# RMSNorm moved into the preceding projection passes, and the attention bias added by TensorE

## The chip, the cores and the metric

The kernel runs on the 8 cores of one Trainium2 chip, one program on all of them, without exchange between cores. A core works on 1,024 tokens of one of the four sequences: even cores on the first half, odd cores on the second. The metric is the device time of the slowest core, in microseconds (us).

## What is computed

One layer of a streaming encoder, d_model 2048, 2,048 tokens in each sequence:

```
def rms_norm(x, g):
    y = xf * lax.rsqrt(jnp.mean(xf * xf, axis=-1, keepdims=True) + EPS)
    return (y * g).astype(x.dtype)
def swiglu(x, w_gu, w_down):
    a, b = jnp.split(x @ w_gu, 2, axis=-1)
    return (jax.nn.silu(a) * b) @ w_down
...
h = h + 0.5 * swiglu(rms_norm(h, g_ffn1), w_ffn1_gu, w_ffn1_down)        # D_FF 5632
u = rms_norm(h, g_mix)
z = u @ w_in                                  # q, k, v of 8 heads A and 8 heads B, and forget gates
o_a = chunked_relpos_attention(...)           # 576-key band, s = q k^T * scale + bias(distance), softmax
o_b = forgetting_attention(...)               # causal, s = q k^T * scale + F[t] - F[s], softmax
h = h + concat(o_a, o_b) @ w_out
h = h + 0.5 * swiglu(rms_norm(h, g_ffn2), w_ffn2_gu, w_ffn2_down)
h = h + sigmoid(rms_norm(h, g_ple) @ w_ple_gate) * (p @ w_ple_proj)
return rms_norm(h, g_final)
```

## The kernel before

The residual `H` (8 tiles of 128 tokens x 2048, f32) and its normalized transpose `xnT` (bf16) stay in SBUF. Weights are read from HBM in f32 and cast to bf16 by DMAs on the POOL queue; all other DMAs are on the SP queue. A core needs keys and values of the tokens before its own, so it computes the first half of the layer twice: for `x_prev`, then for `x_own`.

The stages, in order, with the lines that issue them: `load_H(x_prev)` (L477), `ffn` (L478), `norm_to_xnT(1)` and `inproj(0)`; `load_H(x_own)` (L482), `ffn`, `norm_to_xnT(1)` and `inproj(1)`; some small preparation; attention; the output projection (L699); `ffn(2)` (L703); `norm_to_xnT(3)`; the gate (L747 to L761); `norm_stats` and the output.

- **A norm** (`norm_stats` L248, `norm_to_xnT` L266). ScalarE (ACT) squares the eight tiles with a running sum (L253), one Sqrt for all (L256), VectorE (DVE) takes the reciprocal (L259), then a barrier: every engine waits for all others and for all DMAs. SP loads the gain, 1 MB, into `gbc`. Then for each tile DVE scales `H` into one of two buffers `xn` (L276), TensorE (PE) makes 16 transposes (L282) into PSUM banks 6 and 7, and ACT copies both banks to `xnT` (L285). A barrier ends it. There are seven runs of the stats, and six of the transposes.
- **An FFN** makes 11 passes. A pass computes four 128-column blocks of silu(a)*b (L351, L356, L361, L364), then `rowproj_pass` (L290) multiplies them with 512 rows of the down projection: for each of 8 token tiles and 4 column groups four matmuls (L295) into one of two banks, and a DVE instruction (L300) that adds the bank to `H`. The first weights, `load_gu(0)`, are asked for behind the norm's barrier. A barrier ends the FFN.
- **The input projection** asks for its weights `win` behind the norm's barrier, and matmuls into four banks (L419, L435); results go to HBM. A barrier ends it.
- **Attention** goes through 16 heads; a head of kind A has 16 units (128 keys x 512 queries, 8 for each of two query groups), a head of kind B 28. A unit is a q k matmul (L606) into one of four banks, for B further matmuls into the same bank (L613, L617); an Exp on ACT to `PT`; two matmuls with `PT` (L645 for the output, L648 for the denominator). The q k matmuls run three units ahead. For A, DVE first adds the bias tile `bm` to the scaled scores into `stmp` (L627), and Exp reads `stmp` (L631); for B, Exp reads PSUM (L637). At the end of a query group DVE takes a reciprocal of the denominators (L654) and multiplies (L656). At the first unit of a head, `ensure_head` (L663) issues the loads of the next one on SP: q, k, k, v, v, and for A the eight tiles of `bm` (2 MB), to which POOL adds the mask (L669).
- **The gate** first loads eight tiles of p one after the other through one buffer, each with a cast (L720) and two transposes (L722). Then for each of four column blocks and 8 token tiles: 16 and 2 matmuls (L747, L752), a Sigmoid (L755), and two DVE instructions (L758, L761) that add to `H`.

Each engine runs its instructions in the order in which the program issues them, and waits at the first one that isn't ready.

## Time and profile before

| | |
|---|---|
| time of the two runs | 5215.25 and 5282.48 us, median 5248.86 us |
| profiled execution | 4755.94 us, span of its slowest core 4754.3 us |
| spans of the eight cores | 4726.0 to 4754.3 us |
| TensorE clock granted, mean of the cores | 0.935 to 0.939 |
| busy: PE, DVE, ACT, POOL | 4086.5, 1455.2, 684.4, 283.0 us |

The rows below come from one profiled execution, on its slowest core, in microseconds from the start of the span. PE counts as busy from a matmul's issue to its modelled end, so overlapping matmuls of 0.38 us each can start every 0.22 us. The profiled execution is 493 us shorter than the median of the two runs.

### The profile page before, as it was taken

The page shows a single profiled execution, that of the slowest core. Times are in us where ns is not written, and L with a number is a line of the kernel's source. Part 1 is how long each engine was busy: PE and PEld are TensorE (multiplying, and loading weights), DVE is VectorE, ACT ScalarE, POOL GpSimd, SP SyncE. Part 2 cuts the span into 40 slices and gives each one's busy share as a digit, 9 for nine tenths or more (in the row PEclk, how much of TensorE's full clock was granted, in tenths as well). Part 3 has the DMA queues.
Part 4 walks back from the last instruction along what each step waited for, and adds up shares of the span by engine and source line. Part 5 has one row for each costly group of instructions (what it writes and reads, how often), then busy time and mean ns, then how long its engine had stood idle before and what let it go on. Part 6 is the DMA issues. An engine that isn't in the chain of part 4 may idle for free.

```text
span 4754.3 us, 51997 instructions; the slowest of 8 cores (4726.0 to 4754.3 us)
## 1 busy us (share of the span) xinstructions
PE 4086.5 (86%) x18872; PEld 1766.2 (37%) x18872; DVE 1455.2 (31%) x1906; ACT 684.4 (14%) x969; POOL 283.0 (6%) x213
## 2 busy tenths in 40 slices
PE   3999999995968999999958994598969999999765
PEld 2434434432433443443424442144333443443332
DVE  1242242231013223223230113643623223224233
ACT  3000000003021000000030002375030000000122
POOL 0000000000000000000000002300000000000000
PEclk8999999997978999999989996799979999999877
DMA  7664664624547355355306544423155355355043
GB/s 137 74 85 56 74 84 57 74 30 76 109 117 107 54 71 89 54 73 87 54 14 116 110 90 136 117 56 69 36 80 89 54 74 87 54 75 85 9 69 100
DMA packets 420007, 365.97 MB, mean 77 GB/s; under 512 B 45232, under 2 KB 375216, under 8 KB 415792
## 3 DMA queue, kind: packets, MB, share of 16 engines
q0 software_dynamic: 346736, 267.47, 40.3%
q1 hardware_dynamic: 73024, 95.18, 6.4%
q8 instruction: 158, 2.59, 0.2%
q14 instruction: 89, 0.73, 0.1%
HBM read 600.71 MB, written 29.36 MB: 133 GB/s over the span
## 4 chain that ended last, share of the span: by engine, by line
PE 79%; DVE 8%; DMA 5%; issue 3%; ACT 3%; SPq 1%; DVEq 0%; POOL 0%; ACTq 0%; POOLq 0%
PE pf L356 19%; PE pf L351 19%; PE pf L295 19%; PE pf L419 7%; PE pf L435 5%; DVE H_u L300 4%; PE pf L747 2%; PE pf L645 2%; PE pf L648 2%; ACT sq_u L253 2%; PE pf L606 2%; DVE xn_u L276 1%; DVE rden_u L654 1%; DMA win_u<-w_in 1%; PE pf L613 1%
## 5 line engine op out<-in xcount | busy, mean ns | idle before, releaser
L295 PE MATMUL pf<-wd_u,aT_u 128*128 128x512 bf16 x4224 | 1019.9, 378 | 90.1 <-DVE aT_u L364 36.1
L351 PE MATMUL pf<-xnT_u,wgu_u 128*128 128x512 bf16 x4224 | 960.4, 381 | 46.9 <-DMA wgu_u<-w1gu 33.0
L356 PE MATMUL pf<-xnT_u,wgu_u 128*128 128x512 bf16 x4224 | 957.5, 380 | 5.3 <-DMA wgu_u<-w1gu 5.2
L300 DVE SCALAR_TENSOR_TENSOR H_u<-pf,H_u 128x512 f32<-128x512 f32 x1184 | 818.9, 692 | 436.0 <-PE pf L295 393.2
L364 DVE TENSOR_TENSOR aT_u<-pf,sg_u 128x512 bf16<-128x512 f32 x264 | 182.6, 692 | 1713.2 <-PE pf L356 1713.2
L295 PEld LDWEIGHTS pf<-wd_u,aT_u 128*128 128x128 bf16 x4224 | 348.2, 96 | 761.8 <-issue 501.0
L351 PEld LDWEIGHTS pf<-xnT_u,wgu_u 128*128 128x128 bf16 x4224 | 414.4, 98 | 549.5 <-issue 55.2
L356 PEld LDWEIGHTS pf<-xnT_u,wgu_u 128*128 128x128 bf16 x4224 | 413.7, 98 | 506.5 <-issue 10.3
L361 ACT ACTIVATE sg_u<-pf 128x512 f32<-128x512 f32 x264 | 157.6, 597 | 2660.5 <-PE pf L351 2660.4
L419 PE MATMUL pf<-xnT_u,win_u 128*128 128x512 bf16 x1536 | 336.0, 382 | 50.7 <-DMA win_u<-w_in 50.7
L282 PE MATMUL pf<-ident_u,xn_u 128*128 128x128 bf16 x768 | 77.9, 267 | 224.8 <-DVE xn_u L276 216.3
L419 PEld LDWEIGHTS pf<-xnT_u,win_u 128*128 128x128 bf16 x1536 | 151.0, 98 | 234.8 <-issue 56.3
L435 PE MATMUL pf<-win_u,xnT_u 128*128 128x512 bf16 x1024 | 221.7, 379 | 0.0
L126 POOL DMA_DIRECT2D wgu_u<-w1gu x88 | 100.8, 1147 | 1838.0 <-PE pf L351 1541.8
L282 PEld LDWEIGHTS pf<-ident_u,xn_u 128*128 128x128 bf16 x768 | 61.7, 120 | 241.7 <-issue 241.5
L253 ACT ACTIVATE sq_u<-H_u 128x2048 bf16<-128x2048 f32 x56 | 106.9, 1909 | 309.6 <-DVE H_u L300 266.3
L654 DVE RECIPROCAL rden_u<-pf 128x512 f32<-128x512 f32 x32 | 107.5, 3358 | 137.4 <-PE pf L648 137.4
L295 PE MATMUL pf<-wo_u,xnT_u 128*128 128x512 bf16 x512 | 123.4, 383 | 27.5 <-DMA wo_u<-w_out 18.5
L435 PEld LDWEIGHTS pf<-win_u,xnT_u 128*128 128x128 bf16 x1024 | 100.2, 98 | 120.8
L648 PE MATMUL pf<-PT_u,ones_bf_u 128*128 128x512 bf16 (+1 forms) x352 | 144.3, 410 | 0.0
L246 DVE CAST zst_u<-pf 128x512 bf16<-128x512 f32 x48 | 33.2, 692 | 358.5 <-PE pf L419 358.5
L276 DVE SCALAR_TENSOR_TENSOR xn_u<-H_u,rstd_u,gbc_u 128x2048 bf16<-128x2048 f32 x48 | 110.1, 2348 | 32.9 <-DMA gbc_u<-gains 32.2
(90 smaller groups left out, 1660.4 us busy)
## 6 DMA issues: line engine op xcount, KB each, us to landing
wgu_u<-w1gu POOLq DMA_DIRECT2D x88, 1024.0 KB, 13.9
wd_u<-w1d POOLq DMA_DIRECT2D x22, 2048.0 KB, 27.6
...
```

Source lines behind the costliest of these rows:

```text
L253: k.op(k.act, lambda t=t: nc.scalar.activation(out=sq[:], in_=H[:, t, :], func=AF.Square, accum_out=ss[:, t:t + 1]), reads=[tH[t]], writes ...
L276: k.op(k.dve, lambda t=t, s=s: nc.vector.scalar_tensor_tensor(out=xn[s][:], in0=H[:, t, :], scalar=rstd[:, t:t + 1], in1=gbc[:], op0=ALU.m ...
L295: k.op(k.pe, lambda t=t, cg=cg, jl=jl, bank=bank: nc.tensor.matmul(pf[bank][:, :], lhsT=act_aps[jl][:, t * 128:(t + 1) * 128], rhs=wd_slot ...
L300: k.op(k.dve, lambda t=t, cg=cg, bank=bank: nc.vector.scalar_tensor_tensor(out=H[:, t, cg * 512:(cg + 1) * 512], in0=pf[bank][:, :], scala ...
L351: k.op(k.pe, lambda c=c, s=s, jj=jj, tg=tg, bg=bg: nc.tensor.matmul(pf[bg][:, :], lhsT=wgu[s][:, c, jj * 128:(jj + 1) * 128], rhs=xnT[:, c ...
L356: k.op(k.pe, lambda c=c, s=s, jj=jj, tg=tg, bu=bu: nc.tensor.matmul(pf[bu][:, :], lhsT=wgu[s][:, c, 256 + jj * 128:256 + (jj + 1) * 128], ...
L361: k.op(k.act, lambda bg=bg, ss_=ss_: nc.scalar.activation(out=sg[ss_][:], in_=pf[bg][:, :], func=AF.Silu), reads=[tpf[bg]], writes=[t_sg[s ...
L364: k.op(k.dve, lambda bu=bu, ss_=ss_, asl=asl, jl=jl, tg=tg: nc.vector.tensor_tensor(out=aT[asl][:, jl, tg * 512:(tg + 1) * 512], in0=pf[bu ...
L419: k.op(k.pe, lambda c=c, s=s, hh=hh, tg=tg, bank=bank: nc.tensor.matmul(pf[bank][:, :], lhsT=win[s][:, c, hh * 128:(hh + 1) * 128], rhs=xn ...
L435: k.op(k.pe, lambda c=c, s=s, t=t, bank=bank: nc.tensor.matmul(pf[bank][:, :], lhsT=xnT[:, c, t * 128:(t + 1) * 128], rhs=win[s][:, c, :], ...
L648: k.op(k.pe, lambda: nc.tensor.matmul(pf[pd_][:, c0 * 128:512], lhsT=ones_bf[:], rhs=PT[pt][:, c0 * 128:512], start=u["first"], stop=u["la ...
L654: k.op(k.dve, lambda: nc.vector.reciprocal(out=rden[r_][:], in_=pf[pd_][:, :]), reads=[tpf[pd_]], writes=[t_rden[r_]])
```

## The change

The standalone norms are replaced by three functions. `norm_part1(t)` does the statistics of one tile (Square, Sqrt, reciprocal) and scales it into `xn`; `norm_part2(t)` does its transposes and copies; `norm_all()` runs them over all tiles with part 2 two tiles behind part 1. `norm_all` is used for the two norms of the raw inputs. The four other transposed norms are issued inside the last `rowproj_pass` of the stage before: after the four column groups of tile t come part 2 of tile t-2 and part 1 of tile t. The final norm is issued inside the last column block of the gate, tile by tile, with its output DMA. Gains are loaded ahead, into one buffer. `load_H(x_own)` moves ahead of `inproj(0)`. The buffers of the norms are now allocated for the whole kernel, so no barrier stands between a norm of a raw input and the first weight loads behind it.

In attention of kind A, DVE turns the loaded bias (`bmf`, one buffer instead of two) into bf16 with mask and scaling (`bmb`, two buffers), PE adds it to the scores by a matmul with the identity, and Exp reads PSUM. POOL's mask addition goes away.

```diff
-        def norm_stats(): ...
-        def norm_to_xnT(gi): ...
+        def norm_stats_tile(t, junk_ap, junk_t):
+            k.op(k.act, lambda: nc.scalar.activation(out=junk_ap, in_=H[:, t, :], func=AF.Square,
+                                                     accum_out=ss[:, t:t + 1]),
+                 reads=[tH[t]], writes=[junk_t, t_sst[t]])
+            k.op(k.act, lambda: nc.scalar.activation(out=rstd[:, t:t + 1], in_=ss[:, t:t + 1], func=AF.Sqrt,
+                                                     scale=1.0 / D, bias=EPS_AP[:, 0:1]),
+                 reads=[t_sst[t], t_eps], writes=[t_rst[t]])
+            k.op(k.dve, lambda: nc.vector.reciprocal(out=rstd[:, t:t + 1], in_=rstd[:, t:t + 1]),
+                 reads=[t_rst[t]], writes=[t_rst[t]])
+        def norm_part1(t):
+            s = t % 2
+            norm_stats_tile(t, xn[s][:], t_xn[s])
+            k.op(k.dve, lambda: nc.vector.scalar_tensor_tensor(
+                out=xn[s][:], in0=H[:, t, :], scalar=rstd[:, t:t + 1], in1=gbc[:],
+                op0=ALU.mult, op1=ALU.mult), reads=[tH[t], t_rst[t], t_g], writes=[t_xn[s]])
+        def norm_part2(t):
+            s = t % 2
+            for half in range(2):
+                for c in range(8):
+                    cc = half * 8 + c
+                    k.op(k.pe, ... nc.tensor.transpose(out=pb[half][:, c, :], in_=xn[s][...], identity=ident[:]),
+                        reads=[t_xn[s], t_id], writes=[tpb[half]], inc=(c == 7))
+                k.op(k.act, lambda half=half: nc.scalar.copy(
+                    out=xnT[:, half * 8:(half + 1) * 8, t * 128:(t + 1) * 128], in_=pb[half]),
+                    reads=[tpb[half]], writes=[tX[t]])
+        def norm_all():
+            for t in range(NT):
+                if t >= 2:
+                    norm_part2(t - 2)
+                norm_part1(t)
+            norm_part2(NT - 2)
+            norm_part2(NT - 1)
...  (rowproj_pass, behind the four column groups of tile t)
+                if with_norm:
+                    if t >= 2:
+                        norm_part2(t - 2)
+                    norm_part1(t)
+            if with_norm:
+                norm_part2(NT - 2)
+                norm_part2(NT - 1)
...  (ffn)
+                    if pi == NP - 2:
+                        load_gain(next_gain)
...
         load_H(x_prev)
-        ffn(0, w1gu, w1d)
-        norm_to_xnT(1)
+        load_gain(0)
+        norm_all()
+        ffn(w1gu, w1d, 1)
+        load_H(x_own)
         inproj(0)
-        load_H(x_own)
-        ffn(0, w1gu, w1d)
-        norm_to_xnT(1)
+        load_gain(0)
+        norm_all()
+        ffn(w1gu, w1d, 1)
         inproj(1)
...  (emit_qk, kind A)
+                    k.op(k.pe, lambda: nc.tensor.matmul(
+                        pf[sc][:, :], lhsT=ident[:], rhs=bmb[s][:, di, :], start=False, stop=True),
+                        reads=[t_id, t_bmb[s]], writes=[tpf[sc]], inc=True)
...  (emit_soft, kind A)
-                    k.op(k.dve, ... out=stmp[sm][:], in0=pf[sc][:, :], scalar=SCALE, in1=bm[s][:, di, :], ...
-                    k.op(k.act, ... out=PT[pt][:], in_=stmp[sm][:], func=AF.Exp, bias=bias_ap),
+                    k.op(k.act, lambda: nc.scalar.activation(out=PT[pt][:], in_=pf[sc][:, :], func=AF.Exp,
+                                                             scale=SCALE, bias=bias_ap),
...  (ensure_head, behind load_head)
-                        k.op(k.pool, lambda: nc.gpsimd.tensor_tensor(out=bm[s_][:], in0=bm[s_][:], in1=amask[:], ...
+                        k.op(k.dve, lambda: nc.vector.scalar_tensor_tensor(
+                            out=bmb[s_][:], in0=bmf[:], scalar=1.0 / SCALE, in1=amask[:], op0=ALU.mult, op1=ALU.add),
+                            reads=t_bmf + [t_am], writes=[t_bmb[s_]])
...  (output projection: load_gain(2) ahead, with_norm in the last of 4 passes; ahead of the gate's p tiles:)
+            load_gain(4)
...  (gate, behind the two DVE instructions of a tile)
+                    if cb == 3:
+                        so = t % 2
+                        norm_stats_tile(t, xn[so][:], t_xn[so])
+                        k.op(k.dve, ... out=ob[so][:], in0=H[:, t, :], scalar=rstd[:, t:t + 1], in1=gbc[:], ...
+                        k.dma(k.sp, out[t * 128:(t + 1) * 128, :], ob[so][:], T("out"), ...
```

## Rows read from the trace of the kernel before

**Rows 1.** The page: span, and busy time of each engine.

```profile
span 4754.3 us, 51997 instructions; the slowest of 8 cores (4726.0 to 4754.3 us)
PE 4086.5 (86%) x18872; PEld 1766.2 (37%) x18872; DVE 1455.2 (31%) x1906; ACT 684.4 (14%) x969; POOL 283.0 (6%) x213
```

**Rows 2.** Windows: stretch, length, busy PE PEld DVE ACT POOL, granted clock, DMA share, GB/s.

```profile
1068.00:1115.00 47.00, 12.01 (x128) 9.69 (x128) 18.75 (x10) 33.70 (x34) 0.00 (x0) 0.65 0.07 23
1115.00:1139.00 24.00, 0.00 (x0) 0.00 (x0) 0.00 (x0) 0.00 (x0) 3.44 (x3) 0.50 0.90 114
1385.00:1413.00 28.00, 0.00 (x0) 0.00 (x0) 0.17 (x1) 14.01 (x14) 0.00 (x0) 0.50 0.85 300
4538.00:4572.00 34.00, 2.60 (x14) 0.95 (x14) 2.41 (x8) 2.61 (x7) 2.29 (x3) 0.50 0.95 166
```

**Rows 3.** Groups by line: busy us, mean ns of one, idle before and its releaser.

```profile
L300 DVE SCALAR_TENSOR_TENSOR H_u<-pf,H_u 128x512 f32<-128x512 f32 x1184 | 818.9, 692 | 436.0 <-PE pf L295 393.2 <-DVE H_u L300 25.7
L276 DVE SCALAR_TENSOR_TENSOR xn_u<-H_u,rstd_u,gbc_u 128x2048 bf16<-128x2048 f32 x48 | 110.1, 2348 | 32.9 <-DMA gbc_u<-gains 32.2
L253 ACT ACTIVATE sq_u<-H_u 128x2048 bf16<-128x2048 f32 x56 | 106.9, 1909 | 309.6 <-DVE H_u L300 266.3 <-DMA H_u<-x_own 30.1 <-DMA H_u<-x_prev 7.7
L285 ACT COPY xnT_u<-pf 128x1024 bf16<-128x1024 bf16 x96 | 96.5, 1012 | 67.9 <-PE pf L282 62.3
L256 ACT ACT_TABLE_LOAD x6 | 7.7, 1283 | 0.5
L755 ACT ACTIVATE gs_u<-pf 128x512 f32<-128x512 f32 x32 | 19.1, 597 | 100.8 <-PE pf L747 97.2 <-PE pf L752 3.6
```

**Rows 4.** Timeline (start, length, engine, instruction): last pass of the first FFN, norm behind.

```profile
1034.95 19.05 PE L295 MATMUL pf<-wd_u,aT_u 128*128 128x512 bf16 x76 [1.08 <-DVE aT_u L364]
...
1067.62 0.69 DVE L300 SCALAR_TENSOR_TENSOR H_u<-pf,H_u 128x512 f32<-128x512 f32 x1 [0.31 <-PE pf L295]
...
1115.04 1.16 POOL L126 DMA_DIRECT2D wf_u<-w_in  x1 [167.60 <-ACT xnT_u L285]
```

**Rows 5.** Timeline: last Square and reciprocal of a norm; first transposes and copies of another.

```profile
32.95 1.91 ACT L253 ACTIVATE sq_u<-H_u 128x2048 bf16<-128x2048 f32 x1 [0.44 <-DMA H_u<-x_prev]
...
35.51 0.20 DVE L259 RECIPROCAL rstd_u<-rstd_u 128x8 f32<-128x8 f32 x1 [33.30 <-ACT rstd_u L256]
...
1095.18 1.87 PE L282 MATMUL pf<-ident_u,xn_u 128*128 128x128 bf16 x16 [27.73 <-DVE xn_u L276]
1096.28 2.11 ACT L285 COPY xnT_u<-pf 128x1024 bf16<-128x1024 bf16 x2 [8.94 <-PE pf L282]
```

**Rows 6.** Timeline of attention, heads of kind A.

```profile
2908.47 2.48 DVE L627 SCALAR_TENSOR_TENSOR stmp_u<-pf,bm_u 128x512 f32<-128x512 f32 x4 [29.17 <-POOL bm_u L669]
...
2931.62 0.33 SPq L126 DMA_DIRECT2D qT_u<-s_qT  x1
...
2937.46 0.59 PE L645 MATMUL pf<-PT_u,vp_u 128*128 128x512 bf16 x1 [5.71 <-ACT PT_u L631]
...
2942.43 0.38 PE L645 MATMUL pf<-PT_u,vo_u 128*128 128x512 bf16 x1
...
2945.76 8.84 POOL L669 TENSOR_TENSOR bm_u<-bm_u,amask_s_u 128x4096 f32<-128x4096 f32 x1 [27.59 <-DMA bm_u<-rb_toep]
...
3123.22 3.36 DVE L654 RECIPROCAL rden_u<-pf 128x512 f32<-128x512 f32 x1 [2.19 <-PE pf L648]
```

**Rows 7.** Timeline: the starts of the two first FFNs.

```profile
42.32 18.39 DVE L276 SCALAR_TENSOR_TENSOR xn_u<-H_u,rstd_u,gbc_u 128x2048 bf16<-128x2048 f32 x8 [6.61 <-DMA gbc_u<-gains]
...
96.25 3.62 PE L351 MATMUL pf<-xnT_u,wgu_u 128*128 128x512 bf16 x16
...
1422.66 18.49 DVE L276 SCALAR_TENSOR_TENSOR xn_u<-H_u,rstd_u,gbc_u 128x2048 bf16<-128x2048 f32 x8 [5.42 <-DMA gbc_u<-gains]
...
1468.01 2.32 PE L351 MATMUL pf<-xnT_u,wgu_u 128*128 128x512 bf16 x10
```

**Rows 8.** Timeline: first matmuls of the gate's last column block.

```profile
4668.03 3.62 PE L747 MATMUL pf<-wg_u,xnT_u 128*128 128x512 bf16 x16
```

More of the change, by code:

```diff
@@ L246, in copy_on @@
             return k.op(k.dve, lambda: nc.vector.tensor_copy(out=out_ap, in_=in_ap), reads=reads, writes=writes)
-        def norm_stats():
-            with ExitStack() as s2:
-                sq = s2.enter_context(nc.sbuf_tensor(uq("sq"), [128, D], BF16))
-                t_sq = T("sq")
-                for t in range(NT):
-                    k.op(k.act, lambda t=t: nc.scalar.activation(out=sq[:], in_=H[:, t, :], func=AF.Square,
-                                                                 accum_out=ss[:, t:t + 1]),
-                         reads=[tH[t]], writes=[t_sq, t_ss])
-                k.op(k.act, lambda: nc.scalar.activation(out=rstd[:], in_=ss[:], func=AF.Sqrt,
-                                                         scale=1.0 / D, bias=EPS_AP[:, 0:1]),
-                     reads=[t_ss, t_eps], writes=[t_rstd])
-                k.op(k.dve, lambda: nc.vector.reciprocal(out=rstd[:], in_=rstd[:]), reads=[t_rstd], writes=[t_rstd])
-                k.barrier()
         EPS_AP = sb("eps_ap", [128, 1], F32)
@@ L290, in rowproj_pass, with load_gain @@
-        def rowproj_pass(wd_slot, t_wd, act_aps, act_tiles, nrow, scale, pbase):
+        xn = [sb(f"xn{i}", [128, D], BF16) for i in range(2)]
+        t_xn = [T(f"xn{i}") for i in range(2)]
+        gbc = sb("gbc", [128, D], F32)
+        t_g = T("gbc")
+        t_sst = [T(f"ss{t}") for t in range(NT)]
+        t_rst = [T(f"rstd{t}") for t in range(NT)]
+        def load_gain(gi):
+            k.dma(k.sp, gbc[:], gains[gi], t_g)
+        def norm_stats_tile(t, junk_ap, junk_t):
[7 more added lines that the diff above has]
+                 reads=[t_rst[t]], writes=[t_rst[t]])
@@ L533, in build @@
             t_hd = [[T(f"hd{i}_{j}") for j in range(5)] for i in range(2)]
-            bm = [sbt(f"bm{i}", [128, 8, 512], F32) for i in range(2)]
-            t_bm = [[T(f"bm{i}_{j}") for j in range(8)] for i in range(2)]
+            bmf = sbt("bmf", [128, 8, 512], F32)
+            t_bmf = [T(f"bmf{j}") for j in range(8)]
+            bmb = [sbt(f"bmb{i}", [128, 8, 512], BF16) for i in range(2)]
+            t_bmb = [T(f"bmb{i}") for i in range(2)]
             amask = sbt("amask_s", [128, 8, 512], F32)
@@ L541, in build @@
             NST = 3
-            stmp = [sbt(f"stmp{i}", [128, 512], F32) for i in range(NST)]
-            t_stmp = [T(f"stmp{i}") for i in range(NST)]
             rden = [sbt(f"rden{i}", [128, 512], F32) for i in range(2)]
@@ L562, in load_head @@
                         for di in range(8):
-                            k.dma(k.sp, bm[s][:, di, :], rb_toep[h, di], t_bm[s][di])
+                            k.dma(k.sp, bmf[:, di, :], rb_toep[h, di], t_bmf[di])
             NSC = 4
@@ L601, in emit_qk @@
                 extra = []
+                if u["kind"] == "A":
+                    extra.append("bias")
                 if u["kind"] == "B":
@@ L695, in build @@
             load_o(0)
+            load_gain(2)
             for pi in range(4):
@@ L698, in build @@
                     load_o(pi + 1)
-                rowproj_pass(wo[pi % 2], t_wo[pi % 2], [oT[:, pi * 4 + jl, :] for jl in range(4)], list(tX),
-                             4, 1.0, 4)
+                rowproj_pass(wo[pi % 2], t_wo[pi % 2], [oT[:, pi * 4 + jl, :] for jl in range(4)],
+                             lambda t: [tX[t]], 4, 1.0, 4, with_norm=(pi == 3))
             k.barrier()
-        ffn(2, w2gu, w2d)
-        norm_to_xnT(3)
+        ffn(w2gu, w2d, 3)
         with ExitStack() as s2:
@@ L717, in build @@
             t_gs = [T(f"gs{i}") for i in range(2)]
+            ob = [s2.enter_context(nc.sbuf_tensor(uq(f"ob{i}"), [128, D], F32)) for i in range(2)]
+            t_ob = [T(f"ob{i}") for i in range(2)]
+            load_gain(4)
             for t in range(NT):
@@ L800, in _host_constants @@
         rel = d // 64 + qq - kk
-        am[di] = np.where((rel >= 0) & (rel <= 8), 0.0, NEG)
+        am[di] = np.where((rel >= 0) & (rel <= 8), 0.0, NEG / SCALE)
     sel8 = np.zeros((128, 8, 128), np.float32)
```

69 lines of the change are left out of this document (15 added, 54 removed).

## The prediction, written before the change was timed

> **What bounds the kernel now.** I read the busy line first: PE 4086.5 of 4754.3 us [rows 1]. The FFN, projection and gate matmuls run back to back at full clock: 16 in 3.62 us [rows 7], less 0.38 for the last one's length [rows 6], is 0.216 us each. The change leaves these matmuls alone, so it works on the rest, some 670 us. The windows show where that lies [rows 2]: a norm (1068 to 1115) in which PE works 12.0 of 47 us, a wait for weights (1115 to 1139), a load of `H` (1385 to 1413), a wait for p tiles (4538 to 4572). The timeline shows the rest. In kind A, PE stands still 5.71 us when DVE takes its reciprocal [rows 6], and the eight heads run from 2908.5 to 3123.2 = 214.7 us, 26.8 a head.
>
> The question for each part: does the standing time go, or does another engine's queue put it back?
>
> **The four norms inside a projection pass (term +76, between +38 and +83).** Before, from the first matmul of the last pass to the request for the next weights: 1115.04 - 1034.95 = 80.1 us [rows 4], of which the pass, with DVE's last add, is 33.4, or 4.1 a tile.
>
> After, follow tile t through the queues. Behind its last matmul PE has the transposes of t-2, ACT has the two copies of t-2 ahead of the Square of t, and DVE has the reciprocal and the scaling of t ahead of all adds of t+1. So DVE waits for ACT, ACT for PE, and PE, with only two banks for its sums, for DVE's adds: it gets through the first two column groups of t+1 and stops. That is a ring, and its steps add up:
>
> - transposes to the first copy 1.10, two copies 2.11, Square to the end of the reciprocal 35.71 - 32.95 = 2.76 [rows 5]
> - scaling 2.35, first add of t+1 0.69 [rows 3]
> - eight matmuls of the last two column groups, and three hops between engines, at an estimated 0.1 each.
>
> After a stop of 5.71 us the first twelve intervals between matmuls take 2942.43 - 2937.46 = 4.97 us, 0.41 each [rows 6]: the 1.2 GHz level; the 0.38 us matmul that follows is at 2.4. In the ring PE stops for 4 to 6 us in every tile, which is nearest to this row, so I take 0.41: eight are 3.3 us. The ring is 1.10 + 2.11 + 2.76 + 2.35 + 0.69 + 3.3 + 0.3 = 12.6 us a tile. At 0.216 it is 11.0.
>
> The Trainium skill, "TensorE: Matmul & The Clock Gate", section HAM oscillation, says that a loop which lets PE idle between its bursts comes back to the slow clock in each round. By that rule a tile takes the 12.6, without it the 11.0; [rows 6] agree with the rule.
>
> The pass: first tile 4.1; to the second no copies stand in the way but a table load of 1.28 does [rows 3], 11.6; to the third 10.3; five rings 63; then the last tile's transposes of t-2, copies, Square, scaling, its own transposes and copies, 11.8. Sum 100.8, against 80.1: **+20.7**. At full clock 89.6, +9.5. I take +19, four times: +76. DVE's work alone would be 4.1 + 0.2 + 2.35 = 6.6 us a tile; that is not what sets the pace.
>
> **The norm of `x_prev` (-4, between -22 and +8).** `load_gain` is now behind 8 MB of `H` on SP, and the first weights on POOL no longer wait for a barrier. `norm_all` can scale nothing before the gain is in, and `xn` also takes the Square's unused output, so tile t+2 waits for the transposes of t. Per tile ACT has two copies, a Square and a Sqrt, 2.11 + 2.1 + 0.4 = 4.6 us. From the gain's landing: 2.35 + 1.10 + 2.11 = 5.6 to the end of tile 0, plus 7 x 4.6 = 37.8 to the end of tile 7. Before, the gain was in at 42.32 and the second token group, which needs tile 7, began at 96.25 [rows 7]. The last `H` tile landed at 32.95 [rows 5]; a gain behind it at the same rate, an eighth of 28 us, is in at 36.5, and the group begins at 74. If the 12 MB of weights take half of the DMA engines, both take twice as long, and it begins at 104. I put it at 92.
>
> **The norm of `x_own` (-36, between -40 and -32).** `H` is loaded already, and weights travel while the norm runs. The gain is asked for at 1385.8 and takes 5.4 us (32.2 over six waits, [rows 3]), up to 9 beside weights. So tile 7 is done at 1391 to 1395 plus 37.8, about 1431, where the second token group began at 1468.01 [rows 7].
>
> **What that load now collides with (+18, between 0 and +22).** The load of `x_own` is issued at the same moment as the weights of `inproj(0)`. Before, PE waited 24 us for these at a DMA share of 0.90; the `H` load took 28 us at 0.85 [rows 2]. That is 21.6 and 23.8 us of all engines, 45.4 together. If they share evenly, the weights come some 20 us later. I take 18. Nothing else waits on `H` there.
>
> **Attention, kind A (-43, between -58 and -18).** DVE's bias work (L627) leaves the units; a unit is now four matmuls, 0.86 us, beside an Exp of about 0.7. Sixteen units are 14 us instead of 26.8. But the cast of the next head's bias now stands in DVE's queue, and behind it the reciprocals of the running head; PE has the first bias matmul of the next head ahead of the last three units of this one. The loads go out when a head is done: q at 2931.62, all of the bias in at 2945.76, 14.1 us [rows 6]. The cast, 128 x 4096 on DVE, is not in the trace; twice the 128 x 2048 row is 4.7 us [rows 3], bounds 2.4 (a faster mode) and 8.84 (POOL's add). The release comes at 14.1 + 4.7 + 0.1 = 18.9 us, when PE has stood since about 13. Then 11 matmuls finish the head: 4.6 us cold, 2.4 warm, and 0.3 until SP sees it: 23.8 or 21.6 a head. The reciprocal behind the cast, 3.36 + 0.69, ends while these run. Six such heads are 143, the first an estimated 19 (the next bias, in the same buffer, waits only for the first cast), the last, with no bias behind it, 14: 176 against 214.7. The start is 4 us earlier, as the cast replaces POOL's 8.84. That makes -43; with warm matmuls and a first head of 17, -58; with a cast of 8.84, six heads are 4.1 longer each, -18.
>
> **The gate's start (+7, between +2 and +10).** SP now has the 1 MB gain ahead of the eight p tiles, whose chain is the 34 us in which PE waits [rows 2]. Alone 5.4 us; beside weights at a DMA share of 0.95 more.
>
> **The last norm (-11, between -13 and -8).** In the last column block a tile now goes Sigmoid, two DVE instructions, Square, Sqrt, reciprocal, scaling, and the two DVE instructions of the next tile queue behind that scaling. Sigmoid and Sqrt displace each other's table. From one tile to the next: 0.69 + 0.69 + 2.1 + 1.28 + 0.3 + 0.2 + 2.35 + 0.55 of hops = 8.2 us; the table load and Sigmoid (0.6, [rows 3]) on the way back are shorter than scaling. The first starts about 4672.5 (4668.03 + 3.9 + 0.6, [rows 8]), the eighth is scaled at 4738, and 1 MB goes out in about 5: 4743 against 4754.3.
>
> The Trainium skill, "ScalarE: Activation LUTs", section What ACT_TABLE_LOAD costs, adds a drain of 1380 ns to each load. By that rule this term would be 0 and the sum +18; the 0.5 us of idle time ahead of six loads [rows 3] speaks against it.
>
> **Sum.** -4 + 76 + 18 - 36 - 43 + 7 - 11 = **+7 us**; all low ends together give -93, all high ends +65. The profiled execution goes from 4755.9 to about 4763. The two runs have a median 493 us above it. The terms are waits, not full-clock matmuls, so I carry them over as microseconds: 5249 + 7 = **5256 us**. What the norms no longer cost in one place, DVE's and ACT's queues charge in another.
>
> **Rivals.** About 2%, 105 us, is what a measurement of this kernel can tell from no change.
>
> - *PE stays warm.* The ring keeps PE at 2.4 GHz: four passes 38 us shorter, heads 11 us: 5207. For it: later matmuls of the same burst run at 2.4 GHz. Against: the first twelve don't [rows 6]. Chance 0.15, within 2%.
> - *The norms vanish behind the matmuls.* DVE alone sets the pace at 6.6 us a tile: 8 x 6.6 + 11.8 = 64.6, 15.5 less than before, four times -62 instead of +76: 5118. It is faster by 2% once a tile takes under 8.6 us. For it: ACT and DVE are idle most of the pass. Against: the order of DVE's queue, which puts the reciprocal of t ahead of the adds of t+1. Chance 0.09.
> - *Slower: ACT reloads its table in every tile of the four passes.* Copy, Square and Sqrt would take turns: two loads of 1.28 x 8 tiles x 4 = +82: 5338; it passes 2% from 1.6 us a load on, or a ring of 16 us. Against: only six loads for seven Sqrts [rows 3], none at a Square or Copy behind one. Chance 0.08.
>
> The forecast itself has 0.62; 0.06 is left for contention and spread I haven't seen, on both sides. Faster: 0.09 and 0.02 of that, 0.11. Slower: half of the table case and the rest, 0.09. Within 2%: 0.80. The range for 8 in 10 goes from 5165 (nearly all low ends) to 5320 (all high ends), which also takes in most of the 34 us by which the two runs lie off their median.
>
> **What would show it.** Right: passes of 95 to 104 us from the first matmul to the next weight request, with DVE idle before the reciprocal for ACT, and tiles 12 to 13 us apart; `win` later than 35 us after its request; heads of 21 to 24 us in which DVE's cast waits for `rb_toep` and PE for the cast. Wrong: tiles under 9 us apart, table loads inside the passes, bias in well before 14 us, or a first FFN that begins before 80.

## The result and the profile after

The changed kernel takes 4907.84 us in the median of 14 runs (4768.35 to 5125.39), the kernel before 4858.45 us in the median of 12 (4750.65 to 5420.37). In many executions of either kernel the cores of one die, or of both, run at a lower granted clock and take some per cent longer, and by their times both runs shown ahead of the prediction were such ones, so everything below compares executions and cores where that is not seen. There the ratio of after to before is 1.0032, with a 95% interval of 1.0019 to 1.0046: the change made the kernel some 15 us slower, which is less than the 2% that count as a difference.

So the relative forecast, +7 us, lay near (+15), while the time on record, 5256 us, and its range, 5165 to 5320, were wrong: the runs compared are 4751 to 4759 us before and 4768 to 4772 after, and the median of all 14 runs, 4907.84, lies outside the range too.

Core 5 of the profiled execution (span 4766.1 us, granted clock 0.942) is read against core 5 of before, 4754.3 us [rows 1]. First the windows, with the columns of [rows 2]: the fused pass with its norm, the wait for the in-projection's weights, the norm of `x_own`, the gate's start.

```profile
1068.00:1115.00 47.00, 24.82 (x136) 12.54 (x136) 20.16 (x23) 16.62 (x20) 0.00 (x0) 0.78 0.00 1
1123.00:1171.00 48.00, 0.00 (x0) 0.00 (x0) 0.00 (x0) 0.00 (x0) 3.44 (x3) 0.50 1.01 231
1424.00:1467.00 43.00, 22.72 (x157) 16.37 (x158) 19.87 (x15) 31.06 (x39) 0.70 (x1) 0.55 1.16 145
4556.00:4598.00 42.00, 2.60 (x14) 0.95 (x14) 2.35 (x8) 2.61 (x7) 3.72 (x4) 0.50 0.94 163
```

The wait for the weights is 48 us now and not 24, at a transfer share of 1.01 and twice the bytes per second. Next the groups by line, as in [rows 3]:

```profile
L308 DVE SCALAR_TENSOR_TENSOR H_u<-pf,H_u 128x512 f32<-128x512 f32 x1184 | 819.0, 692 | 472.1 <-PE pf L303 431.1 <-DVE H_u L308 22.2
L262 ACT ACTIVATE xn_u<-H_u 128x2048 bf16<-128x2048 f32 x56 | 107.1, 1913 | 224.0 <-DVE H_u L308 188.7 <-DVE H_u L784 18.2 <-issue 17.1
L689 DVE SCALAR_TENSOR_TENSOR bmb_u<-bmf_u,amask_s_u 128x4096 bf16<-128x4096 f32 x8 | 35.4, 4426 | 88.3 <-DMA bmf_u<-rb_toep 88.3
L265 ACT ACT_TABLE_LOAD x13 | 16.7, 1283 | 1.0
L778 ACT ACT_TABLE_LOAD x8 | 10.3, 1283 | 5.3 <-PE pf L770 5.2
```

Adds and Squares are as many and as long as before. What is new are the bias casts, which wait 88.3 us for their data, and 13 table loads for Sqrt: eight of them, and seven of the eight of Sigmoid, lie in the gate's last block.

One tile of a fused pass, in order of time (start, length, engine and line, in brackets the idle time before and its releaser):

```profile
1046.33 3.50 PE L303 MATMUL pf<-wd_u,aT_u 128*128 128x512 bf16 x8 [4.80 <-DVE H_u L308]
...
1049.66 1.06 PE L283 MATMUL pf<-ident_u,xn_u 128*128 128x128 bf16 x16
...
1050.37 2.11 ACT L286 COPY xnT_u<-pf 128x1024 bf16<-128x1024 bf16 x2 [7.51 <-PE pf L283]
...
1050.56 1.89 PE L303 MATMUL pf<-wd_u,aT_u 128*128 128x512 bf16 x8
1052.38 1.91 ACT L262 ACTIVATE xn_u<-H_u 128x2048 bf16<-128x2048 f32 x1
...
1054.87 0.16 DVE L268 RECIPROCAL rstd_u<-rstd_u 128x1 f32<-128x1 f32 x1 [4.18 <-ACT rstd_u L265]
1055.15 2.35 DVE L274 SCALAR_TENSOR_TENSOR xn_u<-H_u,rstd_u,gbc_u 128x2048 bf16<-128x2048 f32 x1
1057.42 1.48 DVE L308 SCALAR_TENSOR_TENSOR H_u<-pf,H_u 128x512 f32<-128x512 f32 x2
...
1058.25 3.57 PE L303 MATMUL pf<-wd_u,aT_u 128*128 128x512 bf16 x8 [5.80 <-DVE H_u L308]
```

This is the ring of the prediction. PE stands still for 5.80 us until DVE has added; DVE had waited 4.18 us for ACT's Sqrt, and ACT had first to copy the transposes that came behind PE's matmuls. The first matmuls after the stop take 0.4 us each, the 1.2 GHz level (granted clock 0.50 from 1058.25 to 1061.6). From the end of one stop to the next it is 11.92 us here, and 12.0 on the mean of five tiles (1046.33 to 1106.36), a stretch whose window shows a granted clock of 0.79:

```profile
1046.00:1106.00 60.00, 31.61 (x160) 15.21 (x160) 25.94 (x31) 21.13 (x25) 0.00 (x0) 0.79 0.00 0
```

The four other places. The start, where the first scaling waits for the gain, the eighth tile is copied and the two token groups begin:

```profile
16.67 0.16 DVE L268 RECIPROCAL rstd_u<-rstd_u 128x1 f32<-128x1 f32 x1 [14.48 <-ACT rstd_u L265]
42.97 2.35 DVE L274 SCALAR_TENSOR_TENSOR xn_u<-H_u,rstd_u,gbc_u 128x2048 bf16<-128x2048 f32 x1 [26.14 <-DMA gbc_u<-gains]
...
76.51 2.11 ACT L286 COPY xnT_u<-pf 128x1024 bf16<-128x1024 bf16 x2 [2.07 <-PE pf L283]
...
77.07 5.18 PE L365 MATMUL pf<-xnT_u,wgu_u 128*128 128x512 bf16 x16
...
85.55 3.62 PE L365 MATMUL pf<-xnT_u,wgu_u 128*128 128x512 bf16 x16
```

The request for weights behind the pass and the first matmul that has them:

```profile
1123.24 1.16 POOL L126 DMA_DIRECT2D wf_u<-w_in  x1 [186.58 <-issue]
...
1171.41 43.81 PE L435 MATMUL pf<-xnT_u,win_u 128*128 128x512 bf16 x192 [51.27 <-DMA win_u<-w_in]
```

Two windows of that wait:

```profile
1130.00:1140.00 10.00, 0.00 (x0) 0.00 (x0) 0.00 (x0) 0.00 (x0) 0.00 (x0) 0.50 1.02 294
1150.00:1160.00 10.00, 0.00 (x0) 0.00 (x0) 0.00 (x0) 0.00 (x0) 0.00 (x0) 0.50 1.12 170
```

The core first moves 294 GB/s, about what the load of `H` had alone, 300 [rows 2], and 170 later: as far as the rates tell, `x_own` went nearly whole ahead of the weights.

Attention, two heads with a bias: DVE's cast waits for the bias, PE for the cast.

```profile
2934.82 4.43 DVE L689 SCALAR_TENSOR_TENSOR bmb_u<-bmf_u,amask_s_u 128x4096 bf16<-128x4096 f32 x1 [9.32 <-DMA bmf_u<-rb_toep]
...
2957.08 4.42 DVE L689 SCALAR_TENSOR_TENSOR bmb_u<-bmf_u,amask_s_u 128x4096 bf16<-128x4096 f32 x1 [9.71 <-DMA bmf_u<-rb_toep]
...
2961.65 0.58 PE L632 MATMUL pf<-bmb_u,ident_u 128*128 128x512 bf16 x1 [7.02 <-DVE bmb_u L689]
```

The last block of the gate, one tile:

```profile
4699.97 1.91 ACT L262 ACTIVATE xn_u<-H_u 128x2048 bf16<-128x2048 f32 x1 [1.68 <-DVE H_u L784]
...
4702.05 1.28 ACT L265 ACT_TABLE_LOAD   x1
4703.35 0.30 ACT L265 ACTIVATE rstd_u<-ss_u,eps_ap_u 128x1 f32<-128x1 f32 x1
4703.66 1.28 ACT L778 ACT_TABLE_LOAD   x1
...
4704.09 2.35 DVE L790 SCALAR_TENSOR_TENSOR ob_u<-H_u,rstd_u,gbc_u 128x2048 f32<-128x2048 f32 x1 [0.18 <-DVE rstd_u L268]
```

Laid end to end, the stages of core 5 give the whole difference of 11.8 us:

| Stage (core 5, us) | before | after | measured | predicted |
|---|---|---|---|---|
| start to the second token group (norm of `x_prev`) | 96.25 | 85.55 | -10.7 | -4 [-22, +8] |
| four passes with their norms | 80.1, 80.4, 180.1, 80.0 | 99.4, 98.8, 199.3, 98.3 | +75.2 | +76 [+38, +83] |
| request for `win` to its first matmul | 24.3 | 48.2 | +23.9 | +18 [0, +22] |
| norm of `x_own` to the second token group | 82.2 | 49.3 | -33.0 | -36 [-40, -32] |
| attention, heads with a bias | 243.8 | 194.6 | -49.2 | -43 [-58, -18] |
| first output weights | 13.1 | 19.4 | +6.3 | none |
| gate's start | 36.2 | 42.6 | +6.4 | +7 [+2, +10] |
| gate's last block and end | 86.3 | 72.2 | -14.0 | -11 [-13, -8] |
| everything else, none over 2.0 | | | +6.9 | 0 |

(A pass is counted from its first matmul to the next request for weights; the third number is all four passes of the output projection, of which the last is fused.)

### The profile page after: what moved, and what is told of

Its sections match the earlier page's. It is cut to its first block, busy times and chain, and to the rows that moved or that the text cites. A ratio compares the mean times of both kernels' runs of the same rounds, so it can differ in the third digit from the quotient of the medians.

```text
span 4870.7 us, 51617 instructions; the slowest of 8 cores (4752.4 to 4870.7 us)
## 1 busy us (share of the span) xinstructions
PE 4241.3 (87%) x19000; PEld 1824.6 (37%) x19000; DVE 1413.9 (29%) x1835; ACT 712.6 (15%) x1032; POOL 212.3 (4%) x205
## 4 chain that ended last, share of the span: by engine, by line
PE 79%; DVE 5%; issue 5%; DMA 5%; ACT 4%; SPq 1%; DVEq 0%; POOL 0%; ACTq 0%; POOLq 0%
PE pf L303 20%; PE pf L370 20%; PE pf L365 20%; PE pf L435 7%; PE pf L451 5%; DVE H_u L308 3%; ACT xn_u L262 2%; PE pf L770 2%; DMA win_u<-w_in 1%; SPq L126 1%; PE pf L665 1%; PE pf L668 1%; PE pf L626 1%; ACT xnT_u L286 1%; PE pf L638 1%
## 5 line engine op out<-in xcount | busy, mean ns | idle before, releaser
L303 PE MATMUL pf<-wd_u,aT_u 128*128 128x512 bf16 x4224 | 1085.3, 399 | 191.5 <-DVE H_u L308 139.7
L365 PE MATMUL pf<-xnT_u,wgu_u 128*128 128x512 bf16 x4224 | 1002.5, 393 | 15.8 <-DMA wgu_u<-w2gu 15.8
L370 PE MATMUL pf<-xnT_u,wgu_u 128*128 128x512 bf16 x4224 | 996.7, 391 | 1.6 <-DMA wgu_u<-w2gu 1.6
L303 PEld LDWEIGHTS pf<-wd_u,aT_u 128*128 128x128 bf16 x4224 | 365.4, 99 | 899.1 <-issue 699.8
L365 PEld LDWEIGHTS pf<-xnT_u,wgu_u 128*128 128x128 bf16 x4224 | 424.4, 101 | 549.9 <-issue 160.0
L370 PEld LDWEIGHTS pf<-xnT_u,wgu_u 128*128 128x128 bf16 x4224 | 422.8, 100 | 531.8 <-issue 137.6
L303 PE MATMUL pf<-wo_u,xnT_u 128*128 128x512 bf16 x512 | 135.2, 411 | 71.2 <-DVE H_u L308 44.6
L126 POOL DMA_DIRECT2D wgu_u<-w1gu x88 | 100.8, 1147 | 1899.3 <-PE pf L365 1713.8
L262 ACT ACTIVATE xn_u<-H_u 128x2048 bf16<-128x2048 f32 x56 | 107.1, 1912 | 223.5 <-DVE H_u L308 188.1
L770 PE MATMUL pf<-wg_u,xnT_u 128*128 128x512 bf16 x512 | 123.1, 396 | 11.0 <-ACT gs_u L778 11.0
L668 PE MATMUL pf<-PT_u,ones_bf_u 128*128 128x512 bf16 (+1 forms) x352 | 131.7, 375 | 0.0
L286 ACT COPY xnT_u<-pf 128x1024 bf16<-128x1024 bf16 x96 | 96.9, 1009 | 234.4 <-PE pf L283 230.2
```

The source lines that it names most:

```text
L126: ins = eng.h.dma_start(out=out_ap, in_=in_ap, **kw)
L262: k.op(k.act, lambda: nc.scalar.activation(out=junk_ap, in_=H[:, t, :], func=AF.Square, accum_out=ss[:, t:t + 1]), reads=[tH[t]], writes=[ ...
L303: k.op(k.pe, lambda t=t, cg=cg, jl=jl, bank=bank: nc.tensor.matmul(pf[bank][:, :], lhsT=act_aps[jl][:, t * 128:(t + 1) * 128], rhs=wd_slot ...
L365: k.op(k.pe, lambda c=c, s=s, jj=jj, tg=tg, bg=bg: nc.tensor.matmul(pf[bg][:, :], lhsT=wgu[s][:, c, jj * 128:(jj + 1) * 128], rhs=xnT[:, c ...
L370: k.op(k.pe, lambda c=c, s=s, jj=jj, tg=tg, bu=bu: nc.tensor.matmul(pf[bu][:, :], lhsT=wgu[s][:, c, 256 + jj * 128:256 + (jj + 1) * 128], ...
L668: k.op(k.pe, lambda: nc.tensor.matmul(pf[pd_][:, c0 * 128:512], lhsT=ones_bf[:], rhs=PT[pt][:, c0 * 128:512], start=u["first"], stop=u["la ...
```

## The experiments

**Theory:** the norm's work is cheap; what costs are orders in queues. In the passes it is the ring (PE, ACT, DVE each behind another's work on a different tile), at the wait for `win` the load of `x_own` beside it, in attention the single bias buffer and the moment of its refill, at the start the gain behind `x_prev`. **Rivals:** the slow clock makes the passes long; the new norm, with Sqrt and reciprocal in every tile, is itself slower; the loads and not their place in the queue set the waits.

All runs below are compared with the kernel before on the same chip. "Changed" is the changed kernel, at 1.0032.

**e1: the ring opened.** The tiles' work is the same; DVE's reciprocal and scaling are put off by one tile, and ACT's copies go behind its sums. So two orders change at once.

```diff
                 if with_norm:
                     if t >= 2:
-                        norm_part2(t - 2)
-                    norm_part1(t)
+                        norm_tr(t - 2)      # PE transposes
+                    norm_sums(t)            # ACT Square, Sqrt
+                    if t >= 2:
+                        norm_cp(t - 2)      # ACT copies
+                    if t >= 1:
+                        norm_scale(t - 1)   # DVE reciprocal, scaling
```

> The changed kernel with one edit: inside the four projection passes the reciprocal and scaling of tile t stand in DVE's queue behind the adds of tile t+1, and the Square and Sqrt of tile t stand in ACT's queue ahead of the copies of tile t-2. All work is the same. Theory (the ring through DVE's, ACT's and PE's queues sets the pace of 12.1 us a tile): the ring is cut, DVE's own work is left, 6.2 to 6.8 us a tile, a pass takes 57 to 63 us instead of 99, the kernel becomes some 155 us shorter than the changed one, ratio to the kernel before 0.968 to 0.975. Rival (the work itself, or contention for PSUM and SBUF, sets the pace): tiles stay at 10 us or more, ratio 0.99 to 1.00.

Measured: ratio 0.9687 (0.9598 to 0.9776). The timeline of core 5, in a pass:

```profile
1056.79 1.89 PE L335 MATMUL pf<-wd_u,aT_u 128*128 128x512 bf16 x8
1056.85 0.15 DVE L316 RECIPROCAL rstd_u<-rstd_u 128x1 f32<-128x1 f32 x1
1057.12 2.35 DVE L318 SCALAR_TENSOR_TENSOR xn_u<-H_u,rstd_u,gbc_u 128x2048 bf16<-128x2048 f32 x1
1057.13 1.91 ACT L307 ACTIVATE xn_u<-H_u 128x2048 bf16<-128x2048 f32 x1 [1.65 <-DVE rstd_u L316]
...
1059.38 1.48 DVE L340 SCALAR_TENSOR_TENSOR H_u<-pf,H_u 128x512 f32<-128x512 f32 x2
...
1060.21 1.89 PE L335 MATMUL pf<-wd_u,aT_u 128*128 128x512 bf16 x8 [1.53 <-DVE H_u L340]
```

The reciprocal of a tile no longer waits, and ACT's Square of the next runs beside the scaling. Tiles come 6.03 us apart (1054.18 to 1060.21), PE stops 1.53 us in each, and its matmuls stay at 2.4 GHz (granted clock 1.00). From the pass's first matmul to the request for weights it is 57.4 us (1022.49 to 1079.87) against 99.4. Four times 42.0 is 168. Three of the kernel's times, 4591.64 to 4593.46, lie some 178 us under the changed kernel's 4771, and a fourth, 4633.28, 138; where the 10 us beyond the passes lie is not worked out. The theory holds: with other orders of the same work a pass is 42.0 us shorter. The prediction's rival of norms behind the matmuls (6.6 us a tile) is what this kernel does. Which of the two orders is worth how much, no run separates.

**e2: the clock alone.** Twenty matmuls of no use to the result are issued behind the second column group of a tile, where PE stands still; nothing else is moved.

```diff
+                    if with_norm and t >= 1 and cg == 1:
+                        for f in range(20):
+                            k.op(k.pe, lambda f=f: nc.tensor.matmul(
+                                pf[f % 4][:, :], lhsT=ident[:], rhs=wd_slot[:, 0, 0:512], start=True, stop=True),
...
```

> The changed kernel with 20 extra matmuls per tile (from the second on) into unused PSUM banks behind the second column group in the four passes, at the place where PE would stand still; their results are not used. Theory (eight cold matmuls are part of the ring): with PE busy they run at the 2.4 GHz level, spaced 0.22 instead of 0.41 us, the tile goes from 12.1 to between 10.5 and 11.2 us, four passes together 25 to 40 us shorter, ratio to the kernel before 0.994 to 0.999. Rival (the clock is not part of the ring; ACT and DVE alone make it): tiles stay at 12 us, ratio 1.003 or above.

Measured: ratio 0.9927 (0.9884 to 0.997). Core 5:

```profile
1057.32 4.48 PE L310 MATMUL pf<-wd_u,ident_u 128*128 128x512 bf16 x20
...
1059.90 0.16 DVE L268 RECIPROCAL rstd_u<-rstd_u 128x1 f32<-128x1 f32 x1 [4.17 <-ACT rstd_u L265]
...
1063.28 1.89 PE L303 MATMUL pf<-wd_u,aT_u 128*128 128x512 bf16 x8 [1.48 <-DVE H_u L313]
```

DVE waits for ACT as it did (4.17 us), but the eight matmuls behind the stop take 1.89 us and not 3.5, and a tile takes 10.30 us (1052.97 to 1063.28). The granted clock of the stretch is 0.99, where it was 0.79:

```profile
1042.00:1104.00 62.00, 48.32 (x302) 24.37 (x302) 31.07 (x36) 27.23 (x32) 0.00 (x0) 0.99 0.00 1
```

A pass is 87.1 us (1021.86 to 1108.97): 12.3 less, four times 49, which is what the ratio shows (1.05% of 4755 is 50). So the slow clock is 1.7 us of the 12.0. The other orders of e1 take a tile from 12.0 to 6.03, and most of what is left there is DVE's own work, 5.09 us. I had expected 25 to 40 us; 49 is more than that.

**e9: the norm unfused again.** The four passes run as before the change, and the changed kernel's own norm over eight tiles behind them.

```diff
-                                 lambda t, asl=asl: [t_aT[asl]], 4, 0.5, 4, with_norm=(pi == NP - 1))
+                                 lambda t, asl=asl: [t_aT[asl]], 4, 0.5, 4)
+                norm_all()
```

> The changed kernel with one part undone: in the four passes the norm is no longer fused. The pass runs as before the change, some 33 us, and the changed kernel's own norm over eight tiles runs behind it (the form that the norm of x_own has: a tile every 4.29 us). Theory (the norm is not what costs the 19 us a pass, but the ring that ties it to the pass's adds, 12 us a tile): 33 us and 4 + 8 times 4.29 us make 70 to 75 us from the pass's first matmul to the next request for weights, against 99 in the changed kernel and 80 in the kernel before; 100 to 120 us shorter than the changed kernel, ratio 0.977 to 0.983. Rival (the new norm with its square root and reciprocal in every tile is itself the slower one): 80 us a pass or more, ratio 0.987 or above.

Measured: ratio 0.9794 (0.9775 to 0.9814). The windows of core 5, pass and then norm:

```profile
1021.00:1055.00 34.00, 30.89 (x128) 10.54 (x128) 22.18 (x33) 5.88 (x7) 0.00 (x0) 1.00 0.00 1
1055.00:1092.00 37.00, 14.92 (x128) 13.02 (x128) 20.49 (x17) 28.74 (x34) 0.00 (x0) 0.53 0.00 0
```

The pass runs at full clock in 33 us and the norm takes 37: 71.3 us together (1021.89 to 1093.17), less than the 99.4 of the fused pass and less than the 80.1 of before [rows 4]. The new norm is the faster one, 4.29 us a tile with ACT as its pace; fusing it in this order cost 28 us a pass. The rival of the slow norm is out.

**e3: attention alone.** The kernel before, with only the change of the bias.

```diff
+                    k.op(k.pe, lambda: nc.tensor.matmul(
+                        pf[sc][:, :], lhsT=ident[:], rhs=bmb[s][:, di, :], start=False, stop=True),
...
-                    k.op(k.dve, lambda: nc.vector.scalar_tensor_tensor(
-                        out=stmp[sm][:], in0=pf[sc][:, :], scalar=SCALE, in1=bm[s][:, di, :],
...
-                        k.op(k.pool, lambda: nc.gpsimd.tensor_tensor(out=bm[s_][:], in0=bm[s_][:], in1=amask[:],
...
+                        k.op(k.dve, lambda: nc.vector.scalar_tensor_tensor(
+                            out=bmb[s_][:], in0=bmf[:], scalar=1.0 / SCALE, in1=amask[:], op0=ALU.mult, op1=ALU.add),
```

> The kernel before with the attention part of the change alone: bias by a matmul with the identity, cast on DVE. The norms are the old ones. Theory (the attention part is worth 49 us by itself): A heads of 22 to 24 us, kind A 47 to 51 us shorter, ratio to the kernel before 0.989 to 0.991. Rival (part of the gain belongs to the norms, by what they leave in the queues): gain under 35 us, ratio above 0.993.

Measured: ratio 0.9901 (0.9872 to 0.9929), 47 us. The medians of the two dies go from 4740.6 and 4740.7 to 4689.9 and 4691.7, 50 us less. That agrees with the 49.2 us of the table: this part of the change is worth having alone.

**e5: the bias one head ahead.** On the changed kernel, the slices of the next bias are requested right behind the cast that reads the present ones.

```diff
-                    if h < 8:
-                        for di in range(8):
-                            k.dma(k.sp, bmf[:, di, :], rb_toep[h, di], t_bmf[di])
...
+                    if hi + 1 < 8:
+                        load_bias(hi + 1)      # behind the cast of hi
```

> The changed kernel, but the eight slices of the next head's bias are loaded right behind the cast that reads the present ones (one head ahead). In the changed kernel the casts of the first eight heads stand 22 to 24 us apart and wait for the bias slices each time. Theory (a head of this part is load, then cast, then matmuls, one after the other, since the one f32 bias tile is refilled only when the head begins): the load of some 16 us runs under the head's matmuls, heads come 14.5 to 15.5 us apart, first part of attention 50 to 55 us shorter than in the changed kernel, ratio to the kernel before 0.990 to 0.993. Rival (the load itself, beside the loads of the q, k and v of the head, is what fills a head): heads stay 20 us or more apart, ratio 1.000 to 1.003.

Measured: ratio 0.9914 (0.9885 to 0.9943). Casts of core 5:

```profile
2945.42 4.42 DVE L692 SCALAR_TENSOR_TENSOR bmb_u<-bmf_u,amask_s_u 128x4096 bf16<-128x4096 f32 x1 [1.45 <-DMA bmf_u<-rb_toep]
2958.91 4.43 DVE L692 SCALAR_TENSOR_TENSOR bmb_u<-bmf_u,amask_s_u 128x4096 bf16<-128x4096 f32 x1 [0.61 <-DMA bmf_u<-rb_toep]
2971.77 4.42 DVE L692 SCALAR_TENSOR_TENSOR bmb_u<-bmf_u,amask_s_u 128x4096 bf16<-128x4096 f32 x1
```

They stand 12.9 to 14.9 us apart where it was 22.3 to 24.0, and the wait for `rb_toep` is 1.45 us or less where it was 9 to 10. From the mask's request to the last reciprocal of this part it is 139.6 us (2897.16 to 3036.77) against 194.6: 55 us. The load was no limit by itself, and neither was the single f32 buffer, which e5 keeps: it was that the buffer was refilled only as a head began.

**e4: the load of `x_own` moved as a whole** behind the first weight block of `inproj(0)`.

```diff
-        load_H(x_own)
         inproj(0)
...
+                    if which == 0 and i == 1:
+                        load_H(x_own)
```

> The changed kernel with the load of x_own issued inside the first input projection, behind the request for its third weight block, instead of ahead of it. Theory (that load and the first weights share the DMA engines): PE's wait for win falls from 48 to 23 to 26 us, nothing else moves, 22 to 25 us shorter than the changed kernel, ratio to the kernel before 0.997 to 0.999. Rival (the weights come late for another reason, the fused norm's barrier or the order on POOL's queue): the wait stays above 40 us.

Measured: 4762.97 and 4763.56 us, about 8 us under the changed kernel's 4768 to 4772 (two times, too few for an interval), where 22 to 25 were expected. A miss, and core 5 shows why:

```profile
1142.47 56.99 PE L437 MATMUL pf<-xnT_u,win_u 128*128 128x512 bf16 x256 [24.83 <-DMA win_u<-w_in]
...
1173.14 3.96 SPq L126 DMA_DIRECT2D H_u<-x_own  x8
...
1217.13 57.20 PE L453 MATMUL pf<-win_u,xnT_u 128*128 128x512 bf16 x256 [17.68 <-DMA win_u<-w_in]
```

The wait of the first block fell by half, but the third block's weights, requested at 1172.54 beside the eight loads of `x_own`, came late, and PE waited 17.7 us there, and up to 22.5 on other cores. Two blocks are 57 us of matmuls (1142.47, 56.99), 28 a block, and a 2 MB block takes 18.9 us from request to landing, the median of the eight: some 9 us of slack a block, too little for 8 MB at once.

**e6: the same load cut up.** One of the eight tiles of `x_own` at each weight block from the second on, the last two and the gain of its norm at the last.

```diff
-        load_H(x_own)
         inproj(0)
...
+                    if which == 0 and i > 0:
+                        own_tile(i - 1)
+                        if i == 7:
+                            own_tile(7)
+                            load_gain(0)
```

> The changed kernel, but the load of x_own is cut over the in-projection of the first tokens: one of its eight tiles at the beginning of each weight block from the second on, two in the last, and the gain vector of the norm behind them. Theory (x_own, 8 MB, costs the weights beside it some 20 to 25 us wherever they are waited for, since a 2 MB weight block takes about 19 us of the 27.6 us that its matmuls last; cut into single megabytes it fits into that slack): the first block's wait falls from 50 to 54 us between the engines' last work and its first matmul to 25 to 28 us, no second block waits (in the run that moved the whole load to the second block, the second block waited 18 to 22 us), and the norm of x_own begins 5 to 9 us sooner since its gain is there: 28 to 36 us shorter than the changed kernel, ratio 0.995 to 0.998. Rival (what the load takes from the weights stays, it only moves): waits of 2 to 4 us at each of the blocks, ratio 1.000 to 1.003.

Measured: ratio 0.9968 (0.9952 to 0.9984), 30 us under the changed kernel. Core 5:

```profile
1147.21 57.92 PE L443 MATMUL pf<-xnT_u,win_u 128*128 128x512 bf16 x256 [26.80 <-DMA win_u<-w_in]
1204.97 55.20 PE L459 MATMUL pf<-win_u,xnT_u 128*128 128x512 bf16 x255
```

On the cores 4 to 7 the first block now comes 20.6 to 24.0 us after its request, where it was 47.1 to 50.7, and no later block waits. The load did not only move; in pieces of 1 MB it fits into the slack. The 30 us hold a second thing: the gain of the norm of `x_own` is asked for earlier too, so that its first scaling no longer waits for it, as it does for 2.37 us in the changed kernel. On core 5 the wait for the first block is 24.5 us of the 27.0 by which the span is shorter.

**e7: the gain ahead of `x_prev`.**

```diff
+        load_gain(0)
         load_H(x_prev)
-        load_gain(0)
```

> The changed kernel, but at the start the gain vector is loaded ahead of x_prev instead of behind it. In the changed kernel the first scaling waits until 42.97 us for the gain, though the first Square ended at 15.9 us. Theory (the gain, not the tiles of x_prev, holds the first norm): first scaling at 16 to 20 us, the norm then keeps step with the tiles of x_prev, and the first FFN begins 12 to 25 us sooner, ratio 0.998 to 1.001. Rival (the weights of the first FFN, which share the transfers, or the tiles themselves hold it): the first FFN begins at most 5 us sooner, ratio 1.002 to 1.004.

Measured: ratio 0.9985 (0.997 to 0.9999), 22 us under the changed kernel. Core 5:

```profile
20.18 2.35 DVE L274 SCALAR_TENSOR_TENSOR xn_u<-H_u,rstd_u,gbc_u 128x2048 bf16<-128x2048 f32 x1 [0.17 <-DVE rstd_u L268]
...
62.26 3.62 PE L365 MATMUL pf<-xnT_u,wgu_u 128*128 128x512 bf16 x16
```

The first scaling starts at 20.18 and not at 42.97, the second token group at 62.26 and not at 85.55: 23.3 us, the whole of what the gain was late. The weights of the first FFN were there in time.

**e8: all of these together** (e1, e5, e6, e7), with the gain of the norm behind attention requested at the eleventh head and not beside the output weights, the final gain behind the p tiles and not ahead of them, and in the gate's last block only the Squares:

```diff
-                        norm_stats_tile(t, xn[so][:], t_xn[so])
-                        k.op(k.dve, lambda t=t, so=so: nc.vector.scalar_tensor_tensor(
...
+                        k.op(k.act, ... AF.Square, accum_out=ss[:, t:t + 1])
+            k.op(k.act, ... out=rstd[:], in_=ss[:], func=AF.Sqrt)
+            k.op(k.dve, ... reciprocal(out=rstd[:], in_=rstd[:]))
+            (then eight scalings and stores, with four output buffers)
```

> All together on the changed kernel: the norm's steps put off by one tile in the four passes (scaling of a tile behind the next tile's adds, transposes ahead of the sums), x_own spread over the in-projection, the bias one head ahead, the gain first at the start, the gain of the norm after attention at the eleventh head instead of beside the output weights, and in the last block only the Squares, with one Sqrt, the scalings and the stores behind it. If the parts add up: 170 + 33 + 52 + 18 + 14 us off the 4766 us of the changed kernel gives about 4480 us, ratio 0.937 to 0.950. Rival (what one part gives back, the next wait takes: more transfers collide when stages come closer): ratio 0.955 to 0.968.

Measured: ratio 0.9476 (0.9356 to 0.9595), lowest 4479.97 us, against 4752.78 for the kernel before on this chip. The ratio rests on three times, 4479.97, 4481.73 and 4529.5. The lower two are some 290 us under the changed kernel's 4771; by the middle of their compared times, e1, e5, e6 and e7 alone are 178, 57, 32 and 25 us under it, 292 together, without the three edits that have no run of their own. On core 5, where the span is 305 us shorter (4460.8), the start to the end of the first fused pass is 66.6 us shorter (42.0 in e1 and 23.3 in e7), the wait for `win` 25.6 (24.5 in e6), attention 55.5 (55 in e5). So these parts nearly add up, and little comes back as a new wait. This version beats both kernels.

## Why the prediction was right or wrong

**The base: wrong.** The step that failed is "The two runs have a median 493 us above it [...] I carry them over as microseconds: 5249 + 7". I took the distance between the two runs and the profiled execution as a constant of the kernel. It was none: the runs of the kernel before that are compared here take 4750.65 to 4758.61 us, as the profiled one, 4755.9. The profiled time plus the sum would have been 4763, and 4768 to 4772 was measured. That +7 lies near +11.8 on core 5 is in part luck: terms were off by 3 to 7 us each, some up and some down, and the table's rows of the output weights, +6.3, and of everything else, +6.9, were not in the sum. 4763 was under my low end, 5165, though the profile itself was of an execution of that length. With one execution 493 us away from the two others, the range had to reach down to it.

**The passes: right, in size and cause.** +75.2 against +76, tiles 12.0 us apart against 12.6, passes of 98 to 99 us against 100.8 worked out. I had worked out +20.7 a pass and taken +19 without giving a reason; 18.8 was measured, so the last two us of that are luck. The stops, their releasers and the level of the clock are those of the ring. The Trainium skill, "TensorE: Matmul & The Clock Gate", section HAM oscillation, has it that idle time between bursts brings PE back to the slow clock each round: the trace agrees, with a granted clock of 0.79 over five tiles, and e2 prices it, 12.0 to 10.30 us a tile, where I had 12.6 and 11.0. The rival in which PE stays warm is out for the changed kernel.

**The rival of the norms behind the matmuls** fell for this order of the queues and came true for another: DVE sets 6.03 us a tile in e1, where I had 6.6, with a pass of 57.4 us where I had 64.6. What spoke against it, the reciprocal of a tile ahead of the next tile's adds, is an order that e1 changed, together with that of ACT's copies. Its threshold was worked out wrongly: at 8.6 us a tile a pass is as long as the old one, and by the same terms the kernel is 2% faster only under 7.4.

**The table rival** is out in the passes: 13 loads for Sqrt in all, where there were six [rows 3], and eight of the 13 lie in the gate; a fused pass has one, at its first tile.

**`x_own`: right mechanism, undersized.** +23.9, past its own bound of 22. I let the two transfers share evenly; by the rates they did not, and `x_own` went first (294 GB/s, then 170). The first matmul came only 48.2 us after the request, a little more than the 45.4 us that both need one after the other.

**The norm of `x_own`:** -33.0 against -36. The norm itself was quicker than I had it: the gain took some 6.4 us, as I had (5.4 to 9), and a tile 4.29 us against 4.6, so the eighth tile was done 42.1 us after the request (1418.44 to 1460.55) where I had 45. But I let the second token group begin at that moment, and it began 7.2 us later, behind the matmuls of the first.

**The norm of `x_prev`:** -10.7 against -4. That it came near is luck: two errors partly cancel. With 37.8 us of chain behind the landing, a start at 92 puts the landing at 54.2, and the gain was in at 42.97, 11 us sooner. From there the eighth tile was done at 78.6 (76.51 + 2.11), 35.6 us later, as a tile took 4.29 us and not 4.6. But the second token group did not begin then: PE first ran the matmuls of the first group, which began at 77.07, and came to the second at 85.55. That step was not in my chain. (A first FFN that begins before 80 stood among the signs of being wrong; its first matmul did, at 77.07.) What I didn't price either is that this place in SP's queue was itself 23 us worth (e7).

**Attention:** -49.2 against -43. Heads came 22.3 to 24.0 us apart, as worked out (21.6 to 23.8), and the cast took 4.43 where I had 4.7; the first interval, 13.7 us (2921.08 to 2934.82), was put at 19, and that is most of the difference.

**The gate:** its start +6.4 against +7; the last block -14.0 against -11. A tile took 7.95 us where I had 8.2. The Trainium skill, "ScalarE: Activation LUTs", section What ACT_TABLE_LOAD costs, adds a drain of 1380 ns to each load, and by that, an estimate of eight drains, this term would have been 0. Here the load of 4702.05 ends at 4703.33 and Sqrt starts at 4703.35; 13 loads had 1.0 us of idle time ahead of them together. The measurement decides against the rule.

**Unforeseen:** the first output weights. From their request to the first matmul it is 12.9 to 13.2 us on cores 4 to 7 of before, and 14.4, 19.4, 18.4 and 15.1 of after, whose SP queue asks for the gain 0.7 us earlier. With that gain moved away, e8 has 17.2, 12.9, 17.2 and 12.8: gone on two of four cores. What the other two wait for stays open; e8 changes more than this.
